# Turning the prompt's sparse-attention probabilities: scaling by 1/l on VectorE and the transposing form, in place of matmuls with a diagonal of 1/l

## The edit

The diagonals are gone. VectorE multiplies the exponentials of a unit in place by 1/l, two instructions of (t+1)*128 elements per partition for each unit instead of two of 128, and TensorE turns each tile with the transposing form against the constant identity. The semaphore that said "diagonals made" says "probabilities scaled". The wait of the diagonals for the turning two units back is gone with their two buffers.

```diff
-        diag = sb("diag_dsa", [P, 2, 2, P])
...
             def turn_probs(g):
                 u, tiles = groups[g]
-                pe.wait_ge(diag_made, u + 1)
+                pe.wait_ge(scaled, u + 1)
                 if g >= 2:
                     pe.wait_ge(kept, g - 1)
                 for i, (kt, b) in enumerate(tiles):
-                    last = pe.matmul(t_ps[:, g % 2, i * P:(i + 1) * P], sc[:, u % 3, b, kt * P:(kt + 1) * P], diag[:, u % 2, b, :], start=True, stop=True)
+                    last = pe.transpose(t_ps[:, g % 2, i * P:(i + 1) * P], sc[:, u % 3, b, kt * P:(kt + 1) * P], S.ident[:, :])
                 last.then_inc(turned, 1)
...
-            def diagonals(u):
+            def normalise(u):
+                n = (units[u][1] + 1) * P
                 dve.wait_ge(exps, u + 1)
-                if u >= 2:
-                    dve.wait_ge(turned, groups_of(u - 2)[-1] + 1)
                 dve.reciprocal(stat[:, u % 3, 3, :], stat[:, u % 3, 2, :]).then_inc(inverted, 1)
                 dve.wait_ge(inverted, u + 1)
                 for b in range(2):
-                    last = dve.tensor_scalar(diag[:, u % 2, b, :], S.ident[:, :], stat[:, u % 3, 3, b:b + 1], None, ALU.mult)
-                last.then_inc(diag_made, 1)
+                    last = dve.tensor_scalar(sc[:, u % 3, b, 0:n], sc[:, u % 3, b, 0:n], stat[:, u % 3, 3, b:b + 1], None, ALU.mult)
+                last.then_inc(scaled, 1)
```

More of the change, by code:

```diff
@@ L2488, in dsa_prompt @@
         pT = sb("pT_dsa", [P, 2, BANK])
-        diag = sb("diag_dsa", [P, 2, 2, P])
         stat = sb("stat_dsa", [P, 3, 4, 2])
         ident_b = ctx.enter_context(nc.sbuf_tensor("ident_b", [P, P], BF16))
-        scored, biased, inverted, exps, diag_made, turned, kept, summed, out_kept, ident_made = add_sems(
-            nc, *("dp_" + x for x in ("scored", "biased", "inverted", "exps", "diagonals_made", "turned", "probs_kept", "summed", "out_kept", "ident_made")))
+        scored, biased, inverted, exps, scaled, turned, kept, summed, out_kept, ident_made = add_sems(
+            nc, *("dp_" + x for x in ("scored", "biased", "inverted", "exps", "probs_scaled", "turned", "probs_kept", "summed", "out_kept", "ident_made")))
         toep_in = add_sems(nc, *(f"dp_toep_in{i}" for i in range(4)))
@@ L2603, in _ @@
                     add_bias(u + 1)
-                diagonals(u)
+                normalise(u)
         @block.scalar
```

## The program it belongs to

```python
def attend_selected(q, k_sel, v_sel, q_pos, key_idx, valid, tab):
    s = jnp.einsum('nqhd,nqkhd->nhqk', q, k_sel).astype(F32) * HEAD_DIM ** -0.5
    bias = jnp.take(tab, rel_bucket(q_pos[None, :, None] - key_idx), axis=0)
    s = s + bias.transpose(0, 3, 1, 2).astype(F32)
    s = jnp.where(valid[:, None], s, -jnp.inf)
    p = jax.nn.softmax(s, axis=-1)
    return jnp.einsum('nhqk,nqkhd->nqhd', p, v_sel.astype(F32))
...
def dsa_prompt(q, kv, qi, ki, wi, tab):
...
    def block(bi):
...
        idx, valid = select_keys(indexer_scores(qib, wib, ki), q_pos, topk)
        sel = gather(kv, idx)
        return attend_selected(qb, sel[:, :, :, 0], sel[:, :, :, 1], q_pos, idx, valid, tab)
```

## Where the time went without the edit

| | |
|---|---|
| median of 3 executions | 3785.43 us (3776.13 to 3785.69) |
| the profiled execution | 3779.81 us, span 3778.0 us |
| TensorE (PE) busy in the span | 3154.7 us, 84% |
| VectorE (DVE) busy | 1734.0 us, 46% |
| ScalarE (ACT) busy | 905.8 us, 24% |
| mean granted TensorE clock | 0.878 |

### Its profile

How to read it: one execution, slowest core, us unless ns; L and a number is a source line. 1 busy time by engine, 2 the same in 40 slices (tenths; PEclk the granted TensorE clock), 3 DMA queues, 4 the chain that set the end, 5 groups by cost and what they waited for, 6 DMA issues and landing times. The chain is left out here.

```text
span 3778.0 us, 47856 instructions
## 1 busy us (share of the span) xinstructions
PE 3154.7 (84%) x19536; PEld 2899.2 (77%) x19552; DVE 1734.0 (46%) x2434; ACT 905.8 (24%) x1380; POOL 128.2 (3%) x53
## 2 busy tenths in 40 slices
PE   4689778325999999999689844569987999999999
PEld 2689756224999999999479834445664999999998
DVE  1269623453433232333499869373323333232333
ACT  1225324201321111113211141234521322111110
POOL 0112100000000000000012100000000000000000
PEclk7899976655999999999799955679987999999999
DMA  5111137373111111112111000114074111111111
GB/s 180 39 39 39 45 106 247 122 205 96 50 45 50 45 44 45 45 42 82 28 47 48 17 7 13 34 39 131 1 215 151 45 45 45 45 44 45 45 44 69
DMA packets 304496, 257.11 MB, mean 68 GB/s; under 512 B 31313, under 2 KB 279218, under 8 KB 303322
## 3 DMA queue, kind: packets, MB, share of 16 engines
q1 hardware_dynamic: 298079, 223.42, 20.0%
q10 hardware_dynamic: 6300, 32.12, 2.6%
HBM read 226.72 MB, written 62.64 MB: 77 GB/s over the span
## 5 line engine op out<-in xcount | busy, mean ns | idle before, releaser
L364 PE MATMUL ps<-h_given,w_parts_given 128*128 128x352 f32 x6048 | 979.8, 323 | 0.0
L364 PEld LDWEIGHTS ps<-h_given,w_parts_given 128*128 128x128 f32 x6048 | 979.0, 188 | 0.0
L364 PE MATMUL ps<-hidden_ffn,w_parts_given 128*128 128x352 f32 x4176 | 684.2, 326 | 21.2 <-DVE w_parts_given L340 21.2
L364 PEld LDWEIGHTS ps<-hidden_ffn,w_parts_given 128*128 128x128 f32 x4176 | 682.3, 190 | 22.1 <-issue 22.1
L340 DVE TENSOR_TENSOR w_parts_given<-w_given,w_parts_given 128x1024 fp32r<-128x1024 f32 (+2 forms) x154 | 181.9, 1181 | 626.2 <-ACT w_parts_given L336 626.2
L336 ACT ACTIVATE w_parts_given<-w_given 128x1024 fp32r<-128x1024 f32 (+2 forms) x154 | 158.0, 1026 | 914.5 <-PE ps L364 870.8
L1543 DVE TENSOR_TENSOR home<-home,ps 128x1056 f32<-128x1056 f32 (+1 forms) x64 | 80.3, 1254 | 430.4 <-PE ps L364 406.9
L364 PE MATMUL ps<-h_given,w_parts_cd 128*128 128x352 f32 x1152 | 188.4, 325 | 9.7 <-POOL w_parts_cd L340 9.7
L364 PEld LDWEIGHTS ps<-h_given,w_parts_cd 128*128 128x128 f32 x1152 | 188.1, 190 | 9.8 <-issue 9.8
L1998 DVE MATCH_REPLACE8 work<-best,work 128x1024 f32<-128x1024 f32 (+2 forms) x192 | 165.4, 864 | 0.0
L1991 DVE MAX8 best<-work 128x8 f32<-128x1024 f32 (+2 forms) x192 | 154.8, 865 | 0.0
(11 more groups left out here) (413 smaller groups left out, 3574.8 us busy)
## 6 DMA issues: line engine op xcount, KB each, us to landing
kv_early<-in_cache_dsa_kv SPq DMA_DIRECT2D x92, 256.0 KB, 3.1
w_given<-in_w_ffn_gate SPq DMA_DIRECT2D x44, 512.0 KB, 3.8
w_given<-in_w_ffn_up SPq DMA_DIRECT2D x44, 512.0 KB, 3.8
w_given<-in_w_ffn_down SPq DMA_DIRECT2D x32, 448.0 KB, 3.7
w_cd<-in_w_in_cd SPq DMA_DIRECT2D x20, 512.0 KB, 4.0
w_qk<-in_w_in_ab SPq DMA_DIRECT2D x18, 512.0 KB, 3.8
kv_late<-in_cache_dsa_kv SPq DMA_DIRECT2D x36, 256.0 KB, 3.1
x_spill<-home SPq DMA_DIRECT2D x2, 4224.0 KB, 16.4
```

Source lines behind the costliest of these rows:

```text
L364: last = pe.matmul(S.ps[:, j * 1536 + at:j * 1536 + at + size], w[:, k, j, :], x[:, k, t:t + size], start=k == 0 and n == 0, stop=k == kt ...
```

## A guess before measuring

TensorE, busy 178 of 183 us, was taken to bound the stage. Turning 35 to 39 us cheaper, with 7 us given back, made net about 30 us less: 3756 us, range 3743 to 3772.

## On the chip

Run time went down by 0.71%.

| | before | after |
|---|---|---|
| median | 3784.14 us (3776.13 to 3785.69, 4 runs) | 3757.89 us (3751.40 to 3760.85, 4 runs) |
| the profiled execution | 3779.81 us, span 3778.0 us | 3751.40 us, span 3749.6 us |

The ratio after to before is 0.9929, 95% interval 0.9914 to 0.9943: 27 us less (22 to 33). The time lies in the forecast range.

A forecast was written before the change was run, and what follows sets the result against it.

The forecast's parts named there:

- The size of the saving on TensorE: Turning of the tiles on TensorE: 0.12 to 0.135 us less for each of 288 tiles, 35 to 39 us.
- The price on VectorE: 64 wider scalings on VectorE: about 33 us instead of 15, VectorE at some 87 us of a 150 us stage, hidden.
- The term that was mis-sized: Time given back in the stage: 0.2 us for each of 32 units and 1 us at the start, 7 us in all.
- The start: Beginning of the stage: 1 us given back there.
- The give-back of 0.2 us for each unit: Big units' scalings end about 1 us later, ScalarE's exponentials before copies not covered everywhere: 0.2 us for each of 32 units.
- The mechanism: ScalarE's two long exponentials ahead of a group's copy are no longer covered everywhere; within the 0.2 us a unit.
- The strongest way to the other side: Transposes drop TensorE's clock to 0.50, its other 105 us double: near 3890 us; any slower result was given 0.07.

## Review

### Why the prediction was right, and which term was mis-sized

**The cause.** The transposing form issues one record per 128x128 float32 tile where the plain matmul issues two (288 records in place of 576 for the turning), and TensorE is the engine that sets the end of the sparse-attention stage (from VectorE's first bias addition to TensorE's last weighing of the values), busy 144.7 of its 150.0 us after the change. With the form alone (the diagonals still made, the scaling left out) the stage fell from 181.7 to 148.7 us; with the scaling moved but the plain matmul kept it was 182.7 us, and the total 1.0009 of before (0.9998 to 1.0019). So the form gives the whole gain, and moving 1/l (l is the row sum of the exponentials) to VectorE is only its price: the changed kernel turns against the constant identity, so the 1/l that the diagonal carried has to be applied elsewhere.

**The size of the saving on TensorE.** Forecast: 0.12 to 0.135 us less for each of 288 tiles, 35 to 39 us. Measured in the timelines: a full group of four tiles is turned in 0.59 us in place of 1.09, a group of two in 0.37 in place of 0.64. With 64 full and 16 half groups that is 64 x 0.50 + 16 x 0.27 = 36.3 us; the busy time of the turning fell by 36.5 us, from 85.3 to 48.8. The price per tile had been taken from another line of the trace before, which transposed eight tiles in 1.09 us, and it held.

**The price on VectorE.** Forecast: the scalings go from 15 to 33 us and VectorE to 87, hidden. Measured: 30.4 us, VectorE at 84 of 150 us, and 1.0 to 1.3 us of stage time (the difference of two pairs of kernels with and without the scaling in place). One scaling took 517 ns in the mean, and 64 of them end to end are the forecast's 33 us; the two of a unit overlap in the trace, so the busy time is less. The price is mostly hidden, but narrowly: doing each scaling twice, 27 us more of VectorE's time in the stage (84.0 to 111.0), cost 7.5 us of stage, in waits of TensorE for the scaling.

**The term that was mis-sized.** The forecast gave back 7 us: 0.2 us for each of the 32 units (a pair of heads and 128 queries each) and 1 us at the start. Measured: 36.3 - 31.7 = 4.6 us. The start was sized rightly: from VectorE's first bias addition to the first turning took 5.83 us before and 6.97 after, 1.1 us more (the first two rows are of the trace before, the others of the changed kernel):

```profile
2558.25 0.69 DVE L2585 CUSTOM_DVE_ANT_0 sc_dsa<-ps,toep_dsa 128x512 f32<-128x512 f32 x1 [4.75 <-DMA toep_dsa<-dsa_copies]
...
2564.08 2.05 PE L2540 MATMUL ps<-diag_dsa,sc_dsa 128*128 128x128 f32 x16 [0.18 <-DVE diag_dsa L2596]
...
2558.80 0.69 DVE L2584 CUSTOM_DVE_ANT_0 sc_dsa<-ps,toep_dsa 128x512 f32<-128x512 f32 x1 [4.69 <-DMA toep_dsa<-dsa_copies]
...
2565.77 1.09 PE L2539 MATMUL ps<-ident,sc_dsa 128*128 128x128 f32 x8
```

With the scaling moved but the plain matmul kept it was 6.77 us. The 0.2 us between 6.77 and 6.97 may belong to TensorE's clock and not to the scaling: in the changed kernel it was granted at 0.50 from 2561.5 to 2564.5 us, in the other at 1.00 in that part of the stage.

The give-back of 0.2 us for each unit is the term that was off: 6.4 us forecast, 3.5 measured, and not spread over the units. Of these, 2.7 us are four waits of the weighing for ScalarE's copy of the turned tiles, 0.5 us is one wait of a turning for the scaling (at 2703.04 us; with the form alone TensorE waited 0.35 us for a copy in that unit instead), and some 0.2 us are not accounted for. Three of the four waits, 0.83 us each, stand where the first big unit of the next pair of heads follows the unit with four tiles of keys, as here in the timeline of the changed kernel (L2610 takes the exponentials, L2539 turns, L2626 copies, L2550 weighs):

```profile
2596.41 1.15 ACT L2610 ACTIVATE sc_dsa<-sc_dsa,stat_dsa 128x1024 f32<-128x1024 f32 x1
...
2597.54 1.15 ACT L2610 ACTIVATE sc_dsa<-sc_dsa,stat_dsa 128x1024 f32<-128x1024 f32 x1
2597.83 0.42 PEld L2539 LDWEIGHTS ps<-ident,sc_dsa 128*128 128x128 f32 x4 [0.17 <-issue]
2597.83 0.66 PE L2539 MATMUL ps<-ident,sc_dsa 128*128 128x128 f32 x4
...
2598.68 1.08 ACT L2626 ACTIVATE pT_dsa<-ps 128x512 f32<-128x512 f32 x2
...
2599.32 0.66 PE L2550 MATMUL ps<-pT_dsa,dvS 128*64 128x128 f32 x8 [0.83 <-ACT pT_dsa L2626]
```

ScalarE does two exponentials of 1024 elements ahead of the copies, and the copy that the weighing needs starts only at 2598.68; TensorE, now faster, stands 0.83 us. The mechanism was named in the forecast; its size was a guess per unit. The trace before shows how little was to spare at the same place (L2612 exponentials, L2628 copy, L2551 weighing):

```profile
2649.25 1.15 ACT L2612 ACTIVATE sc_dsa<-sc_dsa,stat_dsa 128x1024 f32<-128x1024 f32 x1
...
2650.38 0.59 ACT L2628 ACTIVATE pT_dsa<-ps 128x512 f32<-128x512 f32 x1
...
2651.12 0.66 PE L2551 MATMUL ps<-pT_dsa,dvS 128*64 128x128 f32 x8
```

The copy ended at 2650.97 us and the weighing started at 2651.12, 0.15 us to spare. In both traces the first of the two exponentials starts 0.47 us before the turning of this unit, and two groups are turned ahead of the weighing, each 0.50 us faster after the change; so an estimate from these rows is 2 x 0.50 - 0.15 = 0.85 us of waiting; 0.83 was measured. Copies ahead of the exponentials at these places were not tried.

**From the stage to the total.** The stage lost 31.7 us, the profiled span 28.4 (3778.0 to 3749.6). The rest lies outside the change: the part behind the stage took 1038.1 us before, 1040.8 after, 1035.3 with the scaling moved but the plain matmul kept, 1035.7 with the form alone and 1041.9 with every scaling done twice, without order by what was changed. So the total by itself does not settle terms of 1 to 5 us; the stage's length shows them better, though each is from one trace. That the total, 3757.89 us, lies within 2 us of the forecast 3756 is in part luck: the give-back was put 2.4 us too high, and the part behind the stage, which the forecast left as it was, took 2.7 us more in the profiled execution.

**The strongest way to the other side** was a fall of TensorE's granted clock to 0.50 (1.2 GHz) among the transposes. It did not come: from 2564.6 us, ahead of the first turning, to the end of the stage the clock was 1.00, and with the form alone it was 1.00 over the stage, a quarter of whose records are transposes (288 of 1126). The 0.99 of the changed kernel's stage comes from a stretch before its first transpose: 0.50 from 2561.5 to 2564.5 us, behind two waits of TensorE for VectorE, of 1.11 and 0.85 us. The Trainium skill, "TensorE: Matmul & The Clock Gate", Part 4 (PE-mode transpose), says that a transpose "doesn't count as PE-busy the same way"; by that rule the clock could have fallen among the transposes, and the traces show no such fall.

### What to carry to other kernels

A float32 tile that only has to be turned was cheaper here by the transposing form than by a matmul with an identity or a diagonal, 36 us less of TensorE's time for 288 tiles; the scaling folded into such a product was not free, since it came with the dearer form. (The transposing form against a diagonal was not tried.) When an engine that bounds a stage gets faster, look in the trace before for the places where it only just did not wait: here the few with the longest work ahead of a copy gave time back, not all units equally. Judge small terms by the length of the stage in the trace, since the rest of this program scattered by 6.6 us between kernels that differ only in the stage.

### What the runs showed of the hardware that was not expected

Idle time of VectorE was only in part slack: with VectorE busy 84 of the stage's 150 us, 27 us more of its work, each scaling done twice, cost 7.5 us.

The clock can rise in a run of nothing but transposes. The stage behind this one starts, after 3.91 us of idle TensorE, with 28 transposes in a row (2712.99 to 2719.1 us of the changed kernel). Stretches of that run: window and its length in us, then busy us (records) of TensorE, its weight load, VectorE, ScalarE and GpSimd, granted clock, DMA share, GB/s.

```profile
2713.00:2716.50 3.50, 3.50 (x16) 2.99 (x16) 1.17 (x6) 1.15 (x2) 0.00 (x0) 0.50 0.98 275
2717.20:2719.20 2.00, 1.92 (x11) 1.23 (x9) 1.04 (x2) 0.64 (x2) 0.00 (x0) 0.77 0.99 335
```

The granted clock goes from 0.50 (1.2 GHz) to a mean of 0.77 within it, and from 2718.4 to 2719.1 us it is 1.00 (2.4 GHz), so it rose to the upper level part of the way through. The Trainium skill, "TensorE: Matmul & The Clock Gate", Part 4 (PE-mode transpose), says that the full clock "doesn't engage" for transposes; in this run it did, and the measurement decides.

The transposing form is worth a factor of two on float32 tiles here: the plain matmul takes 0.126 us a record, two a tile (1.16 us for eight records, the last of them 0.28 us long), against 0.13 us a tile (0.66 us for four records, the last 0.27 us long). The Trainium skill, "TensorE: Matmul & The Clock Gate", Terms, gives the transpose mode as four times faster for FP32; the measured factor is two.
